# Encoder layer kernel on eight cores: weight casts and stores moved within the first pass, one output weight cast into the gate buffers, gate products and roots reordered on GpSimd

## What was changed

On **SP**, the three weight stores move from r = 11, 15, 19 to r = 28, 29, 30. In stage 1, SP stores WO0 and WO1 to `wblk` from where they were cast, instead of loading them; later stages load them as before. On **GpSimd**, the ten casts of `CAST_R` move to later chunks. WO0 and WO1 are no longer cast into `wblk`: WO1 is cast at the start of stage 0 into the memory of `gsv`, and WO0 in the middle of SO and RO of stage 0 into its buffer of the ring. One block less goes through the ring. At the start of the FFN, the products of K = 1 and 3 go between the roots of the last WO; to allow it, the first twelve slots of `actT` are now those at 81 to 92, on memory that is free once SO and RO are done. In each period the root for the next input rows is put ahead of the product of that half step. The two adds of chunk 31's x1 rows go from VectorE to GpSimd. On **VectorE**, the copy of `stash` into HB moves from s = 4 to s = 9 of the first period.

```diff
-CAST_R = [4, 7, 10, 13, 16, 19, 22, 25, 28, 30]
+CAST_R = [8, 12, 15, 18, 21, 24, 26, 28, 29, 31]
...
-WSEQ = [(j, k) for j in range(NST + 1) for k in blocks_of(j)]
+WSEQ = [(j, k) for j in range(NST + 1) for k in blocks_of(j) if (j, k) != (1, 'WO1')]
...
+            wo1_early = gsvs[:].rearrange("p n d -> p (n d)").bitcast(BF16).rearrange("p (k n) -> p k n", k=8)
...
-            freeq = [(q, 0) for q in range(NQ)]
+            freeq = [(q, 0) for q in list(range(81, 93)) + list(range(81)) + [93, 94]]
...
             def wslot(j, k):
-                return wbuf[(NSV + WIDX[j, k]) % NW]
+                if (j, k) == (1, 'WO1'):
+                    return wo1_early
+                return wbuf[(NSV + WIDX[j, k]) % NW][:]
...
-                    if r % 4 == 3 and 2 <= u <= NW - NSV + 1:
-                        b = NSV + u - 2
+                    if NCHUNK - 4 <= r < NCHUNK - 1:
+                        b = NSV + r - (NCHUNK - 4)
                         e.wait_ge(d_wc[b], 16)
                         e.dma_start(out=wblk[b], in_=wbuf[b][:].rearrange("p k n -> p (k n)")).then_inc(d_wst, 16)
...
-                        if n < 2 * NW:
+                        if (jn, kn) == (1, 'WO0'):
+                            continue
+                        if NW <= n < 2 * NW:
                             e.wait_ge(d_wst, 16 * (NW - NSV))
-                        if b >= NW:
+                        if kn[:2] == 'WO' or n - NW == WIDX[1, 'WO0']:
+                            e.wait_ge(d_wst, 16 * (NW - NSV + 2))
+                        elif b >= NW:
                             e.wait_ge(d_cast[(b - NW) // 2], 32)
...
+                    if j == 1:
+                        for n in range(2):
+                            e.wait_ge(*wready(1, 'WO%d' % n))
+                            e.dma_start(out=wblk[len(BLK) - 2 + n], in_=wslot(1, 'WO%d' % n).rearrange(
+                                "p k n -> p (k n)")).then_inc(d_wst, 16)
...
-                            for n in range(2):
+                            for n in range(0 if k == NCHUNK - 1 else 2):
                                 t = xrow[c][:, n * 512:(n + 1) * 512]
                                 tt(out=t, in0=t, in1=tmp[n][:], op=ALU.add)._wait_ge(v_x1, 2 * k + n + 1).then_inc(v_xs, 1)
...
-                            if c == 0 and s == (0 if P > 0 else 4) and j + 1 < NT:
+                            if c == 0 and s == (0 if P > 0 else 9) and j + 1 < NT:
...
+                def wo_load(n):
+                    if n == 0:
+                        e.wait_ge(*wread(WIDX[1, 'WO0'] - NW))
+                    else:
+                        e.wait_ge(v_z, NCHUNK)
+                    e.dma_start(out=wslot(1, 'WO%d' % n), in_=w_cols('WO%d' % n).rearrange(
+                        "(kb p) c -> p kb c", p=128)).then_inc(d_wo[n], 16)
...
+                def act_product(K):
+                    j, k = divmod(K, STEPS)
+                    i = k // 2
+                    p = NJ * j + i
+                    e.wait_ge(f_ga, p + 1)
+                    e.wait_ge(f_cv, 2 * K + 2)
+                    if K == 1:
+                        e.wait_ge(v_m2, 8 * NST)
+                        e.wait_ge(p_ro, 8 * NST)
+                    if K == 7:
+                        e.wait_ge(p_wo, 8 * NST)
...
                             wo_rstd(c)
+                            if j == NST and c in (0, 2):
+                                act_product(c + 1)
...
                         wo_roots()
+                        e.wait_ge(d_xr[3], 16 * NST)
+                        for n in range(2):
+                            t = xrow[3][:, n * 512:(n + 1) * 512]
+                            tt(out=t, in0=t, in1=tmp[n][:], op=ALU.add)._wait_ge(v_x1, 2 * NCHUNK - 1 + n).then_inc(g_xs, 1)
...
-                        for b in range(NSV + len(CAST_R), len(BLK)):
+                        for b in range(NSV + len(CAST_R), len(BLK) - 2):
                             to_scratch(b)
+                        wo_load(1)
...
+                        if j == 0 and b == 4:
+                            wo_load(0)
...
                         if s == 2 + late(P) and front_of(P) is not None:
                             front(front_of(P))
+                        if j < NT:
+                            K = STEPS * j + c * PER + s
+                            if K % 2 == 1 and K > 3:
+                                act_product(K)
```

More of the change, by code:

```diff
@@ L144, in build_nc @@
             uT = sb1("uT", [128, 8, T], BF16)
-            gsv = ring1("gsv", 2, [128, D])
+            gsvs = sb1("gsv", [128, 2, D])
             on = ring1("on", 2, [128, D], BF16)
@@ L211, in build_nc @@
             tr, ts_, ys = T3[:, 0], T3[:, 1], T3[:, 2]
+            gsv = [gsvs[:, n, :] for n in range(2)]
+            wo1_early = gsvs[:].rearrange("p n d -> p (n d)").bitcast(BF16).rearrange("p (k n) -> p k n", k=8)
             wk_ = T3[:, 0]
@@ L252, in build_nc @@
                                                     sem("g_ln"))
+            g_xs = sem("g_xs")
             g_y, g_m, g_wrs, v_xs = sem("g_y"), sem("g_m"), sem("g_wrs"), sem("v_xs")
             d_x, d_cs, d_kv, d_wc, d_w = sems("d_x", NX), sems("d_cs", 2), sems("d_kv", 3), sems("d_wc", NW), sems("d_w", NW)
-            d_wst = sem("d_wst")
-            d_cast = sems("d_cast", (len(BLK) - NW) // 2)
+            d_wst, d_wo = sem("d_wst"), sems("d_wo", 2)
+            d_cast = sems("d_cast", (len(BLK) - 2 - NW) // 2)
             d_kst, d_vst, d_rbst, d_hst = sems("d_kst", 2), sems("d_vst", 2), sems("d_rbst", 4), sems("d_hst", 2)
@@ L459, in wslot @@
             def wslot(j, k):
-                return wbuf[(NSV + WIDX[j, k]) % NW]
+                if (j, k) == (1, 'WO1'):
+                    return wo1_early
+                return wbuf[(NSV + WIDX[j, k]) % NW][:]
             def wready(j, k):
+                if j == 1 and k[:2] == 'WO':
+                    return d_wo[int(k[2])], 16
                 n = NSV + WIDX[j, k]
@@ L465, in wready @@
                     return d_wc[n], 16
-                return d_w[n % NW], 16 * (n // NW)
+                q = NSV + WIDX[1, 'WO0']
+                return d_w[n % NW], 16 * (n // NW - (1 if q < n and (n - q) % NW == 0 else 0))
             def wread(n):
@@ L597, in store_x1 @@
                     k = 4 * jp + c
-                    e.wait_ge(v_xs, 2 * k + 2)
+                    if k == NCHUNK - 1:
+                        e.wait_ge(g_xs, 2)
+                    else:
+                        e.wait_ge(v_xs, 2 * k + 2)
                     e.dma_start(out=x1_scr[k * 128:(k + 1) * 128, :], in_=xrow[c]).then_inc(d_x1st[c], 16)
@@ L699, in sync_prog @@
                             e.dma_start(out=hT[:].rearrange("p k t -> p (k t)"), in_=h_scr[j + 1]).then_inc(d_h, 16)
-                            load_w(j + 1, 'WO1')
+                            load_w(j + 1, 'WO1' if j > 0 else 'WO0')
                         else:
@@ L1641, in gpsimd_prog @@
                     z_root(m)
+                def act_product(K):
[9 more added lines that the diff above has]
+                        e.wait_ge(p_wo, 8 * NST)
+                    if K == 23:
+                        e.wait_ge(v_x1, 8 * NST)
+                        e.wait_ge(v_xs, 8 * NST - 2)
+                        e.wait_ge(g_xs, 2)
+                    freed = max(slot[j, i, c4][1] for c4 in range(4))
+                    if freed > 0:
+                        e.wait_ge(f_dn, freed)
+                    for c4 in range(4):
+                        r = slice((c4 % 2) * 128, (c4 % 2) * 128 + 128)
+                        ins = tt(out=actT[:, slot[j, i, c4][0], :], in0=acc[2 * (p % 2)][:, c4 // 2, r],
+                                 in1=acc[2 * (p % 2) + 1][:, c4 // 2, r], op=ALU.mult)
+                    ins.then_inc(f_act, 1)
                 for j in range(NST + 1):
@@ L1733, in gpsimd_prog @@
                             tt(out=t[:, 3:4], in0=t[:, 3:4], in1=mhalf[:, 0:1], op=ALU.pow)._wait_ge(f_ds, 3 * d + 2).then_inc(f_ds, 1)
-                        if j < NT:
-                            k = c * PER + s
-                            K = STEPS * j + k
-                            i, half = divmod(k, 2)
-                            p = NJ * j + i
-                            if half == 1:
-                                e.wait_ge(f_ga, p + 1)
-                                e.wait_ge(f_cv, 2 * K + 2)
-                                if K == 1:
-                                    e.wait_ge(p_wo, 8 * NST)
-                                if K == 2 * 8 + 1:
-                                    e.wait_ge(v_x1, 8 * NST)
-                                    e.wait_ge(v_xs, 8 * NST)
-                                freed = max(slot[j, i, c4][1] for c4 in range(4))
-                                if freed > 0:
-                                    e.wait_ge(f_dn, freed)
-                                for c4 in range(4):
-                                    r = slice((c4 % 2) * 128, (c4 % 2) * 128 + 128)
```

(7 more changed lines are left out.)

## What the kernel has to compute

```python
x1 = x  + RMSNorm(W_out(sig(a_ret) * W_ret_o(Retention(h)) + sig(a_sgu) * W_sgu_o(SGU(h))))   # h = RMSNorm(x)
y  = x1 + RMSNorm(ConvGatedMLP(RMSNorm(x1)))
# Retention: 4 heads, in both directions, in chunks of 128 positions, layernorm, times silu(g)
# SGU: gelu(u) * (w_spatial applied to layernorm(gelu(sv)) within a chunk + bias)
# ConvGatedMLP: h @ w_up (1024 x 5632), 3-tap depthwise convolution, gelu(a) * b, @ w_down (2816 x 1024)
```

## Baseline

| | |
|---|---|
| Time, median of 3 runs | 2231.7 us (2228.79 to 2231.84) |
| The profiled execution | 2229.29 us, span 2227.4 us on its slowest core, core 4 |
| Spans of the 8 cores | 2210.4 to 2227.4 us |
| TensorE (PE) busy | 2175.1 us, 98% of the span |
| Weight loads (PEld), VectorE, ScalarE, GpSimd busy | 49%, 66%, 44%, 42% |
| DMA: SP's queue q1, the casts' queue q0 | 314.06 MB in 44.0%, 38.31 MB in 12.4% of 16 engines' span |
| One product piece into actT (L1752), x704 | 457 ns |
| First pass, second pass, FFN | to about 355 us, to about 1290 us, to the end |

### Profiler output for the unedited kernel

How to read it: one execution, slowest core, us unless ns; L and a number is a source line. 1 busy time by engine, 2 the same in 40 slices (tenths; PEclk the granted TensorE clock), 3 DMA queues, 4 the chain that set the end, 5 groups by cost and what they waited for, 6 DMA issues and landing times.

```text
span 2227.4 us, 36710 instructions; the slowest of 8 cores (2210.4 to 2227.4 us)
## 1 busy us (share of the span) xinstructions
PE 2175.1 (98%) x11605; PEld 1082.8 (49%) x11605; DVE 1473.1 (66%) x3137; ACT 983.3 (44%) x1689; POOL 935.8 (42%) x1640
## 2 busy tenths in 40 slices
PE   6998999999999999999999999999999999999998
PEld 3444444545454545454545576444444444444443
DVE  3675567565555556564646488787878888888773
ACT  4884443324242414141424355555454554554442
POOL 3443334243434353434343254444444444444443
PEclk9999999999999999999999999999999999999999
DMA  9999977995786869686895982011111111111102
GB/s 199 242 248 213 232 160 168 219 301 178 260 224 243 220 247 235 236 230 250 211 271 187 310 222 66 31 56 58 57 58 58 57 58 58 58 57 39 39 31 84
DMA packets 107401, 354.72 MB, mean 159 GB/s; under 512 B 9168, under 2 KB 41552, under 8 KB 86864
## 3 DMA queue, kind: packets, MB, share of 16 engines
q1 hardware_dynamic: 71952, 314.06, 44.0%
q0 software_dynamic: 35264, 38.31, 12.4%
HBM read 320.12 MB, written 94.63 MB: 186 GB/s over the span
## 4 chain that ended last, share of the span: by engine, by line
PE 91%; DMA 5%; SPq 1%; DVE 1%; issue 1%; POOL 0%; ACT 0%; another core or an unknown queue 0%; DVEq 0%; ACTq 0%; POOLq 0%
PE pb L745 32%; PE pb L795 26%; PE pb L825 13%; PE pb L738 13%; DMA z_scr<-kT 3%; DMA T<-w_in 2%; PE pb L752 1%; PE pb L759 1%; DMA v_scr<-v 1%; PE pb L975 1%; PE pb L777 1%; PE pb L958 1%; PE pb L964 1%; PE pb L961 1%; PE pb L807 0%
## 5 line engine op out<-in xcount | busy, mean ns | idle before, releaser
L795 PE MATMUL pb<-HB,WUP 128*128 128x512 bf16 (+1 forms) x3168 | 666.4, 356 | 2.6 <-DVE acc L1412 2.6
L745 PE MATMUL pb<-hT,wbuf 128*128 128x512 bf16 x2304 | 529.6, 379 | 0.0
L1752 POOL TENSOR_TENSOR actT<-acc 128x128 bf16<-128x128 f32 x704 | 299.9, 457 | 466.3 <-DVE acc L1425 426.0
L795 PEld LDWEIGHTS pb<-HB,WUP 128*128 128x128 bf16 x3168 | 309.8, 98 | 308.1 <-issue 4.2
L1145 ACT ACTIVATE acc<-pb,cb,cw 128x512 f32<-128x512 f32 x352 | 272.9, 775 | 400.2 <-PE pb L795 397.1
L825 PE MATMUL pb<-WDN,actT 128*128 128x512 bf16 x1364 | 344.6, 379 | 0.0
L745 PEld LDWEIGHTS pb<-hT,wbuf 128*128 128x128 bf16 x2304 | 220.7, 98 | 230.3
L1423 DVE SCALAR_TENSOR_TENSOR acc<-pb,cw,acc 128x510 f32<-128x510 f32 x308 | 230.6, 749 | 1.6
L1419 DVE SCALAR_TENSOR_TENSOR acc<-pb,cw,acc 128x511 f32<-128x511 f32 x308 | 227.9, 740 | 0.0
L825 PEld LDWEIGHTS pb<-WDN,actT 128*128 128x128 bf16 x1364 | 131.7, 97 | 156.3
L1418 DVE SCALAR_TENSOR_TENSOR acc<-edge,cw,acc 128x1 f32<-128x1 f32 x308 | 97.3, 316 | 159.3 <-ACT acc L1145 159.1
(11 more groups left out here) (163 smaller groups left out, 2922.8 us busy)
## 6 DMA issues: line engine op xcount, KB each, us to landing
wbuf<-wblk SPq DMA_DIRECT2D x117, 1024.0 KB, 8.6
xb<-x_scr SPq DMA_DIRECT2D x62, 512.0 KB, 4.1
out<-xb SPq DMA_DIRECT2D x31, 512.0 KB, 2.6
sg<-x SPq DMA_DIRECT2D x22, 512.0 KB, 21.3
wup_b<-w_up POOLq DMA_DIRECT2D x11, 1024.0 KB, 16.2
WUP<-wup_b SPq DMA_DIRECT2D x11, 1024.0 KB, 16.7
xr<-x SPq DMA_DIRECT2D x16, 512.0 KB, 7.8
yr<-x SPq DMA_DIRECT2D x16, 512.0 KB, 11.4
```

The costliest lines, as they stand in the source:

```text
L745: ins = e.matmul(bank(*key), lhsT=w[:, kb, (b % 4) * 128:(b % 4) * 128 + 128], rhs=rhs[:, kb, :], start=(kb == 0), stop=(kb == 7))
L795: ins = e.matmul(up_pair(K)[:, t * 512:t * 512 + 258] if j == 0 else up_bank(K), lhsT=WUP[ch // 4][:, kb, (ch % 4) * 128:(ch % 4) * 128 + ...
L1752: ins = tt(out=actT[:, slot[j, i, c4][0], :], in0=acc[2 * (p % 2)][:, c4 // 2, r], in1=acc[2 * (p % 2) + 1][:, c4 // 2, r], op=ALU.mult)
```

## Forecast, written ahead of the run

TensorE, 98% busy, bounds the kernel; only its waits and low clock can give. Slowest core 0: 2224.8 - 12.3 - 4 + 2 + 1 = 2211.5, plus 1.9 and half of 2.4, gives 2214.5 us, range 2207 to 2226.

## On the chip

Run time went down by 0.61%.

The changed kernel takes 2218.15 us (median of 22 runs; the kernel before 2231.77 in runs taken in turn with it): a ratio of 0.9939, 95% interval 0.9921 to 0.9957, faster by some 13.6 us. The forecast was 2214.5 in 2207 to 2226. In some runs of any kernel one die is disturbed and the time is longer: ratios and all comparisons leave such runs and dies out (of e3's profile cores 4 to 7), the medians given here do not, and e7's, 2290.93 us, is itself such a run.

The account below looks back on a forecast made before the run.

Parts of the forecast that it names:

- Item 1: First pass: later casts and stores win back the whole loss, 18.2 us on core 4 and 12.3 on core 0.
- the 5 us that would have stayed on core 4 by another cause: First pass: if the slow clock had another cause than the wait, only 13.2 us of waits would go.
- the load falls to about 0.9: First pass up to r=19: 28 us of DMA time leave 15 chunks whose excess was about 7%.
- Item 2: Seam of the passes: the traffic moved there costs 2 us, bounds 0 and 13.
- 7 us of margin: Seam: RO1's cast lands at 424.3, SO1's load takes 12.0 us, and SO1's first matmul comes at 443.1.
- it just fits: End of the first pass, 290 to 350 us: 28 us more DMA time against 27 us free.
- rival A: Traffic only moves to the end of the pass: 13 us at the seam instead of 2, 2225.5 us; chance 0.17.
- Item 3: WO0's cast straight into the ring, wanted 28 us after its issue: costs 1 us, bounds 0 and 8.
- C: Slower: WO0's cast is late and every core stands at WO's first matmul in stage 1, 2246 us; chance 0.05.
- Item 4: Start of the FFN: reordered products, roots, adds and copy gain 4 of 4.7 us of waits, bounds 0 and 5.
- D: First pass loses the same time at later chunks, only the FFN's start counts: 2227.7 us; chance 0.06.
- B: First pass: SP's queue order keeps half the stall, 6 of 12.3 us on core 0, 2220.5 us; chance 0.12.

Follow-up runs that it names:

- e3: Kernel before with only the moved casts and weight stores, both WO blocks still cast into the scratch: 2232.73 us, ratio 1.0004 to the kernel before.
- e7: Changed kernel with only the three weight stores earlier, at r = 20, 24 and 28: ratio 0.9916 to the kernel before.
- e1: Kernel before with only the change at the start of the FFN: 2225.98 us, ratio 0.9977 to the kernel before.
- e12: Changed kernel with casts where they stood before and weight stores at r = 20, 24 and 28: 2214.43 us, ratio 0.9923 to the kernel before.
- e6: Changed kernel with casts up to three chunks earlier and weight stores at r = 20, 24 and 28: 2208.58 us, ratio 0.9918 to the kernel before.
- e8: Changed kernel with only the casts back where they stood before, weight stores late: 2207.5 us, ratio 0.9917 to the kernel before.
- e11: Changed kernel with late casts kept and weight stores back where they stood before: 2215.27 us, ratio 0.9926 to the kernel before.
- e10: Changed kernel with casts and weight stores both back where they stood before: 2221.94 us, ratio 0.9954 to the kernel before.
- e5: Changed kernel without the three weight stores, loading other blocks instead, so its output is wrong: 2207.48 us, ratio 0.9909 to the kernel before.

## Looking back

### Why the prediction was right, and where it was off

**Item 1, the relief of the first pass: right, its account of the load wrong.** The landing fell from 37.5 to 13.0 us, no key product waits, and core 4 leaves the first pass at 334.0 us in place of 355.0: the 18.2 us, and 2.8 that it was ahead by r = 12 already, whose cause was not looked for (the prediction took 337). The 28 us that I allowed a store were about right. Over the kernels before and after and e1 to e12, no core whose stores of z stayed under 28.6 us before 290 us stood for key products; from 29.4 to 32.7 some stood up to 7.9 us in all (e12's core 5 stood 3.2 with 30.0) and some did not (e6's and e12's core 4 with 30.2 and 30.8). The slow clock went with the wait: the granted clock from 210 to 220 us is 1.00 where it was 0.51, so the 5 us that would have stayed on core 4 by another cause are out. By the Trainium skill (TensorE: Matmul & The Clock Gate, Part 1: The HAM clock gate) the throttled state is the default and activity releases it; the trace agrees, here and behind the waits at the seam. But the step "the load falls to about 0.9" failed: the queues' shares still sum to 1.05 from 60 to 265 us (81.0% and 23.8%), because a pass that doesn't stand moves its own traffic faster. What changed is the time to land. And the step took the sum of casts and stores as what has to leave; e8 shows that the stores alone are enough, e11 that the casts alone are not, though they help (12.6 us on the worst core in e10, 6.0 in e11).

**Item 2, the seam: the term that was mis-sized.** I took 2 us within 0 to 13. It was 8.1 on core 4 and 4.9 to 6.9 on cores 5 to 7; on core 2 it was 6.3 by a road that I hadn't named, the store of z at the end of the pass. The low clock behind the longest wait adds some 2.5 us on either core; I had counted it in item 1 and put it at nothing here. Beside that, two steps failed.

The first is "7 us of margin". It is SO1's margin, and RO1's load stands second in the line. In the kernel before, core 4, it was issued at 425.53, and this is its landing and RO1's first matmul:

```profile
wbuf<-wblk SPq DMA_DIRECT2D x1, 1024.0 KB, 18.3
...
444.62 1.89 PE L745 MATMUL pb<-yr,wbuf 128*128 128x512 bf16 x8
```

It landed at 443.8: **0.8 us** of margin.

The second is "it just fits". The balance of 28 us more against 27 us free was near: the busy share rose by 0.55 x 60 = 33 us. But it gives the average only. The casts land in the order of their issue (at 304, 330, 344 and 372 us), and with casts issued at 266, 286, 296 and 314 us beside three weight stores they took 38, 44, 48 and 58 us, so SO0's was still 30 us from landing when RO0's was issued. RO1's took 73.1 in place of 60.6 us. TensorE came to SO0's first matmul 21.0 us earlier than before (408.1, 429.1), RO1's cast landed only 8.3 us earlier (416.0, 424.3). That is 12.7 us lost, less 0.8 of margin and 3.4 by which RO1's load was faster (14.9, 18.3): 8.5, and 8.1 were measured.

This is rival A's mechanism: 8.1 us of its 13, and 10.6 with the clock. e3 shows A in full, all of it paid back, as its WO0 cast still stands in that crowd. By the Trainium skill (DMA: Bandwidth & Descriptors, Queues, rings and completion order) each DMA engine takes turns between queue rows by the packet. The trace agrees in so far as both sides slowed at once here: a cast from 9.7 to 58.0 us, and the stores of z at the end of the pass from 2.9 to between 12.6 and 20.7 on core 4 and 30.25 on core 2.

**Item 3, WO0's cast: 1 us taken, none seen.** Issued at 426.2, it took 29.8 us and landed at 456.0; WO's first matmul in stage 1 came at 461.5. The margin was 5.5 us, and the seam gave it: between issue and use lie RO1's wait (5.3) and the low clock behind it (2.5), without which a cast of 29.8 us would have been 2.3 late. C was closer than its 0.05 sounds. Where the seam is free this cast is quick: 11 to 12 us in e5 to e8 and e10 to e12.

**Item 4, the FFN's start: right.** Forecast 4 us, bounds 0 and 5; the trace shows 4.2 to 4.5 less waiting, e1 alone 5.1 us by its time.

**The sum.** Forecast 17.2 us off 2231.7, measured 13.6. That the profiled execution comes out so near, 2213.4 forecast and 2213.85 measured, is in part luck: it is the fastest of the 22, and its slowest core is core 2, which the sum doesn't have. Core 0, forecast as the slowest at 2211.5, took 2210.0. Core 4, forecast at 2208.2, took 2211.5. On it the seam cost 8.6 us more than taken (6.1 of waits, 2.5 of clock), and 2.8 in the first pass and 1.0 at WO0 came back; this would make 2213.0, so 1.5 us stay unexplained. The rest of the 3.6 is the median: 4.3 us above the profiled execution, where I had allowed 1.1.

Four of the signs named in advance failed. The spans were to lie within some 5 us of each other: they lie 12.8 apart (2199.4 to 2212.2), as the cores pay at the seam unevenly. The clock was to be 1.00 from 80 us on: it is 0.57 and 0.59 behind the waits at the seam. Stores of z were to land in under 28 us: core 2's took 30.25. And TensorE was to wait under 1 us at the FFN's start: it waits 1.1.

D is out, by e10 too: with casts and stores put back, the stall is back. B's price is out, as no half of the stall stayed, but not its mechanism: taking three stores out of SP's queue was enough (e8), taking the casts away was not (e11).

**What stays open.** Core 1 had no wait at the seam in the changed kernel and core 4 three, with the same program. The traces show how: on core 1 the casts issued from 246 to 313 us landed in 15, 23, 32, 41 and 32 us, on core 4 in 31, 38, 44, 48 and 58, so SO0's was 4 us behind on core 1 and 30 on core 4, and RO1's landed at 405.6 and 416.0. Why one core's transfers land sooner no run shows. A version with e8's or e7's edit was not run beside the changed kernel on one chip, and which of the spread versions is best is not shown.

### What to carry to other kernels

When transfers are taken out of a crowded stretch, first find the time by which each remaining store must land and move only until it does: here a store of z under 28.6 us in the midst of the pass cost TensorE nothing, one of 29.4 us or more could cost it several, and at the end of the pass one of 25.8 already cost 2.2. Then work out the stretch that gets them by queue and in order of issue, and take the margin of the last transfer that someone waits for, not of the first; a busy share that just fits hides a queue that is 30 us behind. Two edits that each ease the same wait should be tried apart before they are put in together.

### What was unexpected of the hardware

Busy shares hardly tell an overfull stretch from a full one: in the changed kernel the DMA engines show 1.05 from 60 to 265 us with stores of z landing in 13.7 us (median; the longest 16.9), and the kernel before 1.07 with 22.3 (the longest 37.5). A cast pays dearly for company: at the end of the pass a 1 MB cast went from 9.7 to 58.0 us, a 512 KB store from 2.9 to 20.7, and RO1's cast, with two others ahead of it in its queue, from 56.0 to 59.7 us in seven kernels (e5 to e8, e10 to e12) to 73.1 in this one.
